# The mLSTM's sums of weights in pairs, in two column groups of the array

### Which function is being tuned?

```python
w_intra = jnp.einsum('bhtd,bhsd->bhts', q, k) * jnp.exp(logD - m_t[..., None])
w_inter = jnp.exp(m_inter - m_t)
num = jnp.einsum('bhts,bhsv->bhtv', w_intra, v) + w_inter[..., None] * jnp.einsum('bhtd,bhdv->bhtv', q, C)
den = jnp.sum(w_intra, axis=-1) + w_inter * jnp.einsum('bhtd,bhd->bht', q, n)
h = num / jnp.maximum(jnp.abs(den), jnp.exp(-m_t))[..., None]
```

### What was edited?

The product with v is now issued for every tile at once, the sums of tiles i - 1 and i together after the odd tile's product. The even tile's sum goes to rows 0 to 3 of the bank, the odd tile's to rows 32 to 35, that is to the second group of 32 columns of the array, as does the part that comes from the state `n`. Weight buffers are released two at a time. After the stage VectorE copies both parts out of the banks and adds them. The copy and the add cover only the columns that an odd tile writes.

```diff
--- before.py
+++ after.py
@@ -1092,6 +1092,14 @@
                     nc.tensor.matmul(banks[2 + i % 2][0:n, 0:w], k[:, hd, s0:s0 + n], q[:, hd, t0:t0 + w],
                                      start=True, stop=True).then_inc(d_s, 1)
 
+                def weight_sums(j):
+
+                    hd, r, (b, t0, w) = ALL[j]
+                    e, n, c0 = j % 2, BLK[b][1], t0 - RANGES[r][0]
+                    opens = hd == 0 and (j % 8 in (0, 1, 2, 3))
+                    return nc.tensor.matmul(banks[6 + r][32 * e:32 * e + 4, c0:c0 + w], onecol[0:n, hd, :],
+                                            wbuf[j % 4][0:n, 0:w], start=opens, stop=False, skip_group_check=True)
+
                 warm(3)
                 score(0)
                 for i, (hd, r, (b, t0, w)) in enumerate(ALL):
@@ -1105,25 +1113,28 @@
                         pe.wait_ge(d_numc, c0_ + (hd - 1) * 2 + r + 1)
                     pe.wait_ge(d_w, w0 + i + 1)
                     stop = final and b != SB
-                    if mlstm:
-                        nc.tensor.matmul(banks[6 + r][0:4, c0:c0 + w], onecol[0:n, hd, :], wbuf[i % 4][0:n, 0:w],
-                                         start=(first and hd == 0), stop=(stop and hd == MH - 1), skip_group_check=True)
                     last = nc.tensor.matmul(banks[4 + r][:, c0:c0 + w], vt[0:n, b, hd * 128:(hd + 1) * 128],
                                             wbuf[i % 4][0:n, 0:w], start=first, stop=stop, skip_group_check=True)
+                    if mlstm and i % 2:
+                        if b == SB:
+                            nc.tensor.matmul(banks[7][32:36, c0:c0 + w], onecol[:, hd, :], nq[:, hd, :],
+                                             start=False, stop=False, skip_group_check=True)
+                        for j in (i - 1, i):
+                            last = weight_sums(j)
                     if b != SB:
-                        last.then_inc(d_wu, 1)
+                        if not mlstm:
+                            last.then_inc(d_wu, 1)
+                        elif i % 2:
+                            last.then_inc(d_wu, 2)
                         continue
 
-                    if mlstm:
-                        nc.tensor.matmul(banks[7][0:4, c0:c0 + w], onecol[:, hd, :], nq[:, hd, :],
-                                         start=False, stop=(hd == MH - 1), skip_group_check=True)
                     if state_in is not None and hd == 0:
                         pe.wait_ge(state_in, 16 * 8)
                     for bb in range(NB):
                         last = nc.tensor.matmul(banks[5][:, c0 + bb * TS:c0 + (bb + 1) * TS],
                                                 state[:, bb * MH + hd, :], qs[:, hd, bb * TS:(bb + 1) * TS],
                                                 start=False, stop=(bb == NB - 1), skip_group_check=True)
-                    last.then_inc(d_wu, 1)
+                    last.then_inc(d_wu, 2 if mlstm else 1)
 
             if beside is not None:
                 block.gpsimd(beside)
@@ -1226,14 +1237,20 @@
 
 
     s_den, s_dbc, s_dbu, s_hm, s_sig = (sem(x) for x in ("den", "den_rows", "den_rows_used", "normalised", "sigmoid"))
-    den = negM
+    den, odd_den = negM, flat(mv)[0:4, 0:T]
     with nc.Block() as block:
         @block.vector
         def _(dve):
             v = nc.vector
             for r, (c0, c1) in enumerate(RANGES):
-                last = v.tensor_copy(den[:, c0:c1], banks[6 + r][0:4, 0:c1 - c0])
+                f0 = (128, 0)[r]
+                v.tensor_copy(odd_den[:, f0 + c0:c1], banks[6 + r][32:36, f0:c1 - c0])
+            v.tensor_copy(den[:, 0:256], banks[6][0:4, 0:256])
+            last = v.tensor_copy(den[:, 256:TP], banks[7][0:4, 0:TP - 256])
             last.then_inc(s_dcop, 1)
+            v.drain()
+            v.tensor_tensor(den[:, 128:TP], den[:, 128:TP], odd_den[:, 128:TP], ALU.add)
+            v.tensor_copy(den[:, TP:T], odd_den[:, TP:T])
             v.drain()
             v.scalar_tensor_tensor(out=den, in0=den, scalar=-1.0, in1=den, op0=ALU.mult, op1=ALU.max)
             v.drain()
```

### Where does the old version spend its time?

How to read it: one execution, slowest core, us unless ns; L and a number is a source line. 1 busy time by engine, 2 the same in 40 slices (tenths; PEclk the granted TensorE clock), 3 DMA queues, 4 the chain that set the end, 5 groups by cost and what they waited for, 6 DMA issues and landing times. The chain is left out here.

```text
span 1746.9 us, 30782 instructions
## 1 busy us (share of the span) xinstructions
PE 1626.4 (93%) x12261; PEld 1510.0 (86%) x12261; DVE 818.1 (47%) x1489; ACT 483.9 (28%) x747; POOL 293.6 (17%) x370
## 2 busy tenths in 40 slices
PE   8999999988899999999998899996599999999996
PEld 6999965766498999999998899873498999999996
DVE  5333543544457434443223877237557344443225
ACT  3111322435245222222112322224234222222111
POOL 2411001300000433333002000000302333432000
PEclk8999988989999999999999999987699999999998
DMA  4323061777440232324232222301220323233211
GB/s 137 91 83 85 24 177 43 222 225 225 138 122 25 73 96 72 96 74 122 68 98 85 64 79 81 116 11 55 74 73 25 96 72 96 75 102 100 82 51 52
DMA packets 225844, 160.91 MB, mean 92 GB/s; under 512 B 17949, under 2 KB 206089, under 8 KB 225760
## 3 DMA queue, kind: packets, MB, share of 16 engines
q1 hardware_dynamic: 222480, 157.94, 31.1%
q0 software_dynamic: 3280, 1.85, 0.5%
HBM read 150.13 MB, written 9.89 MB: 92 GB/s over the span
## 5 line engine op out<-in xcount | busy, mean ns | idle before, releaser
L2171 ACT CAST w_high<-ring 128x1024 fp32r<-128x1024 f32 (+1 forms) x148 | 165.6, 1119 | 739.6 <-PE psum L1972 715.7
L1972 PE MATMUL psum<-mixed_high,w_high 128*128 128x280 f32 x1472 | 310.3, 292 | 15.0 <-DVE mixed_low L2368 13.0
L1972 PE MATMUL psum<-mixed_high,w_low 128*128 128x280 f32 x1472 | 312.3, 293 | 0.0
L1972 PE MATMUL psum<-mixed_low,w_high 128*128 128x280 f32 x1472 | 309.3, 292 | 0.0
L2360 DVE TENSOR_TENSOR w_low<-ring,w_high 128x1024 fp32r<-128x1024 f32 (+1 forms) x148 | 237.1, 1602 | 136.2 <-ACT w_high L2171 136.2
L1972 PEld LDWEIGHTS psum<-mixed_high,w_high 128*128 128x128 f32 x1472 | 235.7, 189 | 16.1 <-DVE w_low L2360 13.7
L1972 PEld LDWEIGHTS psum<-mixed_high,w_low 128*128 128x128 f32 x1472 | 236.2, 190 | 0.0
L1972 PEld LDWEIGHTS psum<-mixed_low,w_high 128*128 128x128 f32 x1472 | 233.6, 189 | 0.0
L2576 POOL TENSOR_TENSOR silu<-silu,rstd 128x560 f32<-128x560 f32 x44 | 61.4, 1395 | 603.2 <-DVE silu L2440 603.2
L2440 DVE TENSOR_TENSOR silu<-silu,psum 128x280 f32<-128x280 f32 x88 | 35.3, 443 | 156.1 <-PE psum L1972 154.5
L343 PE MATMUL psum<-normed_high,w_low 128*128 128x280 f32 x448 | 94.6, 292 | 0.0
(11 more groups left out here) (489 smaller groups left out, 3182.1 us busy)
## 6 DMA issues: line engine op xcount, KB each, us to landing
ring<-in_ffn_wd SPq DMA_DIRECT2D x16, 1408.0 KB, 7.0
ring<-in_ffn_wg SPq DMA_DIRECT2D x40, 512.0 KB, 4.0
ring<-in_ffn_wu SPq DMA_DIRECT2D x40, 512.0 KB, 5.2
ring<-in_w_in_even SPq DMA_DIRECT2D x14, 1024.0 KB, 5.4
ring<-in_w_in_odd SPq DMA_DIRECT2D x12, 1024.0 KB, 5.2
ring<-in_cache_fox_k SPq DMA_DIRECT2D x44, 256.0 KB, 4.2
projected<-in_cache_fox_v SPq DMA_DIRECT2D x28, 256.0 KB, 2.9
projected<-in_cache_fox_k SPq DMA_DIRECT2D x20, 256.0 KB, 3.6
```

Source lines behind the costliest of these rows:

```text
L1972: done = mm(banks[2 * tl + a][:, 0:HALF], w, m[a], start=first and s == 0, stop=last and s == 2)
L2171: nc.scalar.copy(dst, src).then_inc(w_hi[p], 1)
```

### How long did it take before?

| | |
|---|---|
| median of three runs | 1754.94 us (1749.29 to 1761.32) |
| span of the profiled execution | 1746.9 us |
| TensorE busy in the span | 1626.4 us, 93% |
| VectorE busy in the span | 818.1 us, 47% |
| mean granted TensorE clock | 0.955 |
| stage of the change (mLSTM), from the timeline | about 241 to 295 us |
| TensorE busy in 254 to 267 us of it | 13.00 us, clock 0.81 |
| VectorE busy in 254 to 267 us of it | 5.24 us |
| sums of weights (L1109), first and last start | 241.5 and 292.6 us |

### What happened to the run time?

Run time stayed within half a per cent, down by 0.36%.

The change made the kernel slightly faster: 1745.72 us (median of 20 runs) against 1750.70 us of the kernel before (20 runs beside them). The ratio of the fast runs is 0.9964 with an interval of 0.9948 to 0.9980, which is 6.3 us less, between 3.5 and 9.1 us; it is not the quotient of the two medians, which differ by 5.0 us (the means of the same runs differ by 5.9 us). The direction was as forecast; the size by the ratio is nearly twice the 3.5 us of the sum.

What follows compares the result with a forecast made beforehand. The prediction took TensorE to bound the mLSTM's decayed attention. Hidden sums of 4.5 us, with 1 us taken off and VectorE's work in slack, gave 3.5 us less: 1751.5 us expected, between 1745 and 1758 us.

Steps and rivals of the forecast that it cites:

- the 3.5 us of the sum: Forecast total for the whole kernel: 4.5 us of hidden sums with 1 us taken off, 3.5 us less, 0.2%.
- The shorter sum hides beside the longer one: mLSTM decayed attention, TensorE: of two sums in different column groups the shorter hides; 1.13 us a head, 4.5 us for four.
- Taking 1 us off, because a pair is still issued in order and weights change between groups: mLSTM sums on TensorE: in-order issue, two instructions of one group first, and weight changes reduce the gain by 1 us.
- VectorE's added 1.5 us before the reciprocal go into slack: Before the reciprocal: two copies out of PSUM, an add and a copy, about 1.5 us, fit in 3.6 us of slack.
- The way to a loss, that nothing overlaps and later sums make VectorE's weights late: mLSTM stage: passes keep groups apart, weights late 0.2 us for 16 pairs, plus an exposed add: 1759 us; no own chance.

### Why the prediction had the direction and missed the size

The kernel became 6.3 us faster (ratio 0.9964, interval 0.9948 to 0.9980). The forecast was 3.5 us faster, well within 1%, and the measured median of 1745.72 us lies just inside its range of 1745 to 1758 us. That owes something to the starting point: the kernel before stood at 1754.94 us in the three runs that the forecast began from and at 1750.70 us in twenty. What the forecast missed is half of the gain: **the main cause has two parts of about equal size, and only one of them was in the sum.** One is that the shorter sum of each pair runs beside the longer, in the other column group; it is worth 3.6 us. The other is that sums issued next to one another need fewer changes between a 4-column and a 128-column stationary, each of which holds TensorE up; it is worth 3.9 us, and the forecast had nothing for it.

The cause is best read from a pair of 272-column tiles at the full clock, from the start of one score to that of the score two tiles on:

| kernel | a pair of tiles | less than before | whole kernel, ratio |
|---|---|---|---|
| before | 3.34 us | | |
| two groups, each sum in its old place | 3.34 us | 0 | 1.0000 (0.9978 to 1.0023) |
| sums in pairs, one group | 3.04 us | 0.30 us | 0.9978 (0.9961 to 0.9995) |
| the change: pairs in two groups | 2.59 us | 0.75 us | 0.9964 (0.9948 to 0.9980) |
| as before, sums with a 128-column stationary (normaliser wrong) | 2.75 us | 0.59 us | 0.9963 (0.9941 to 0.9984) |

To take the clock out of the whole kernel's times, a straight line was drawn for each kernel through time against the mean granted clock of its single runs (before: 35 runs, some 1.2 us per thousandth of clock) and read at 0.951. This gives 1753.3 us before, 1752.9 us with groups alone, 1749.4 us with pairs alone and 1745.8 us for the change in its 32 runs: 3.9 us from pairing, then 3.6 us from the second group, 7.5 us together; the scatter of the runs about the lines leaves 0.2 to 0.4 us open in each reading. The first head, all of it at the full clock, says much the same: from the first work on its weights to its product with the state it took 9.86 us before, 9.07 us with pairs alone and 8.11 us with the change, so four heads would give 3.2 us from pairing and 3.8 us from the second group. The mean clock of the runs was 0.9503 before and 0.9502 after, so the clock is no part of the gain.

- **"The shorter sum hides beside the longer one": right.** With both sums in one group their four instructions held TensorE for 1.01 us, in two groups for 0.55 us. The trace before had shown such an overlap in the products on cached keys, 32 instructions of 128 columns in four groups in 1.08 us. The forecast set their 0.034 us each against 0.136 us of whole-array transposes and read close to four at once; 128-column instructions of the retention stage took 0.11 us, which makes it 3.2. For two groups that changed nothing. The size was a little too high. The forecast priced 272 hidden columns at 0.55 us, the slot of a single sum, and got 4.5 us for 560 columns of each of four heads. That slot holds the change of width too; the columns alone are 0.45 us, which gives 3.7 us, and 3.6 us (by the straight lines) or 3.8 us (by the first head) was measured.
- **Taking 1 us off, because a pair is still issued in order and weights change between groups: this step failed.** Its sign was wrong. Neighbouring sums of the same width paid nothing visible for changing groups (the slot of two was that of one, 0.55 us), and bringing them together saves. Each change between the 4-column stationary and a 128-column one costs 0.15 us in a pair of 272-column tiles: removing all four changes of a pair by widening the stationary saved 0.59 us, removing two by pairing saved 0.30 us. With 16 pairs of tiles, two changes fewer each, that would be 4.8 us, and 3.2 to 3.9 us was measured: in the first head pairing alone saved 0.20 us over the first two tiles, 0.30 us over the 272-column pair and 0.29 us over the four tiles with 272, 144, 16 and 32 columns together, so the short ones give less. The trace before showed it beforehand: the weight load of each sum, and of the product behind it, began only together with its matmul, after 0.36 to 0.46 us of idle time (244.33 and 244.88 us), while between two 128-column products it began 0.23 us ahead (245.22 for 245.45 us). All three steps of a tile took 0.55 to 0.57 us, though the same columns passed in 0.45 us a step in the retention stage of the same trace, which has no sums. A change of width within narrow products did not show this: behind 4-column sums the load of a 32-column stationary began 0.23 us ahead of its matmul. Where between 32 and 128 columns the line lies was not measured.
- **VectorE's added 1.5 us before the reciprocal go into slack: right.** The chain to the reciprocal grew by 1.42 us, and TensorE came to its result 9.75 us after the stage's end, 9.76 us before. With all of VectorE's added work and none of the pairing the kernel took 1.0000 of its former time.
- **The way to a loss, that nothing overlaps and later sums make VectorE's weights late: did not happen.** In the stage after the change the profile names one wait of a matmul for VectorE's weights, 0.3 us, at its start; before it was the same. It puts 12 weight loads of scores down to VectorE, 5.4 us of idle time, but the same load stood idle for the same 0.46 us with pairs in one group, where it is put down to the issue.
- **Where the profile could mislead.** The two profiled executions lasted 1746.9 and 1747.5 us though the mLSTM stage took 55.86 us before and 46.20 us after. The retention stage, whose instructions did not change, took 89.5 us at a clock of 0.83 in one and 96.5 us at 0.75 in the other. A second profile of the changed kernel had 89.5 us at 0.83, one with pairs in a single group 96.4 us at 0.75, and one with two groups and no pairs 97.5 us at 0.74: the change does not set the clock there.

The Trainium skill, page "TensorEngine Tiling (Array Packing)", section "Key Properties", has both halves: different tiles of the array can load weights and run matmuls in parallel, and "Changing tiling mode (not just tile) drains the TensorE". The traces agree with the first: two sums in two groups took 0.55 us, the slot of one. They fit the second, as going between the 4-column sums and the whole array cost 0.15 us each time in a 272-column pair. But they show no mode: that the 4-column product is one by itself, also where the kernel asks for no second group, is an inference from the 128-column variant and the 32-column load.

### What carries over to other kernels?

Price a narrow matmul by what it does to its neighbours as well as by its columns: look at whether the weight load before and behind it starts ahead of its matmul, and compare the start-to-start step with that of the same columns among equals. In this kernel narrow products gathered next to one another saved twice, once for fewer changes of width and once by sharing the array in different column groups; spreading them over groups without gathering them saved nothing. When an effect is a few tenths of a percent, read it from one repeated step at the full clock, since the clock of unrelated stages moves single profiles by as much.

### What was not expected of the hardware?

- Between 128-column neighbours a stationary of 128 columns was cheaper than one of 4 when 272 columns passed: they took 0.46 us a step against 0.55 to 0.57, and the whole kernel came to 0.9963 of its former time. At the clock of 0.951 the line gives 1747.8 us, 5.4 us less than before, without any pairing. With 16 columns it was the other way, 0.24 us a step against 0.13. The variant adds the sums of all heads together, so it is no kernel to use. A stationary whose other columns are zero, apart from the one of its head, would keep the heads apart at the same width; that was not run.
- Two f32 matmuls of two instructions each, issued one after the other, overlapped wholly in two groups: four instructions of 272 columns took 0.63 us, two of them 0.62 us. The order in which they stand, both of one group first, did not hold the other group back.
- The same retention instructions of the changed kernel took 89.5 or 96.5 us from execution to execution, at a clock of 0.83 or 0.75. Over the kernel the granted clock of single runs went from 0.943 to 0.957, and the time with it from 1754.7 to 1737.6 us for the same changed kernel. What decides it was not looked into.
